# One more tile of embedding rows projected before the expert loop, one fewer behind it

### What is the reference?

```python
h = rms_norm(x, g_ffn)
idx, wts = hier_route(h, w_coarse, b_coarse, w_fine, b_fine)      # two experts per row
x = x + moe_ffn(h, idx, wts, w_e_gate, w_e_up, w_e_down)          # silu(h Wg) * (h Wu) Wd
gate = sigmoid(rms_norm(x, g_ple) @ w_ple_gate)
return x + gate * (p @ w_ple_proj)                                # p: 256 columns per row
```

### What does the change do?

`Q0` becomes 2, so seven tiles are projected within the routing and two behind the loop. The seventh uses banks 6 and 7, where one group of unread products is removed; ScalarE copies the last two of the seven between and after the first slots of the expert loop. The core of the diff:

```diff
-        Q0 = 3
+        Q0 = 2
         NQ = NT - Q0
-        late_banks = [(0, 1), (2, 3), (4, 7)]
+        late_banks = [(0, 1), (2, 3)]
...
         def project_banks(i):
-            return (1, 3) if i % 2 == 0 else (4, 5)
+            return (6, 7) if i == NQ - 1 else (1, 3) if i % 2 == 0 else (4, 5)
...
-            return 16 * (NQ // 2 + (t - Q0) // 2 + 1)
+            return 16 * (len(range(Q0 + (t - Q0) % 2, NT, 2)) + (t - Q0) // 2 + 1)
...  ScalarE
-            for i in range(2, NQ):
+            for i in range(2, NQ - 2):
                 if i + 2 < NQ:
                     p_turned(i + 2)
                 projected(i)
             slots_hi(0, 1)
+            for i in range(NQ - 2, NQ):
+                projected(i)
             slots_hi(1, 2)
...
             nc.scalar.activation(pT_late[:, 0:2 * PLE], bank(2), ACT.Copy).then_inc(s_3pT, 1)
-            nc.scalar.activation(pT_late[:, 2 * PLE:3 * PLE], bank(3, PLE), ACT.Copy).then_inc(s_3pT, 1)
...
-            late_rows(2)
...  TensorE
                 if k == 1:
                     ple_project(4)
+                    p_transpose(6)
...
             ple_project(5)
+            ple_project(6)
             pe.wait_ge(s_tab, 1)
-            pe.wait_ge(s_convs, 1 + 2 * (NQ - 1))
-            idle_products(7, 10)
+            pe.wait_ge(s_convs, 1 + 2 * (NQ - 2))
             slots_turned(0, 16, None)
-            idle_products(7, 9)
+            idle_products(3, 9)
...
-            pe.wait_ge(s_3pT, NQ + 2)
+            pe.wait_ge(s_3pT, NQ + 1)
...
-                    pe.wait_ge(s_convs, 1 + 2 * NQ + 2 * (t + 2))
+                    pe.wait_ge(s_convs, 1 + 2 * NQ + 2 * min(t + 2, Q0))
```

### What did one profiled run look like?

How to read it: one execution, slowest core, us unless ns; L and a number is a source line. 1 busy time by engine, 2 the same in 40 slices (tenths; PEclk the granted TensorE clock), 3 DMA queues, 4 the chain that set the end, 5 groups by cost and what they waited for, 6 DMA issues and landing times.

```text
span 1249.5 us, 18080 instructions
## 1 busy us (share of the span) xinstructions
PE 1208.3 (97%) x6276; PEld 1007.8 (81%) x6276; DVE 924.2 (74%) x953; ACT 705.5 (56%) x866; POOL 406.8 (33%) x397
## 2 busy tenths in 40 slices
PE   7999998999999999899999999999999999999998
PEld 6887987788788888578888888888888888886886
DVE  4222976677793325789999999999999999987452
ACT  4322324565562113367777877787777777765221
POOL 2110017655150000134355435543454445432000
PEclk9999999999999999999999999999999999999999
DMA  6995211111263211489999999999999999985521
GB/s 235 296 271 156 67 42 61 68 37 39 96 217 112 84 59 64 142 322 391 391 373 377 381 372 363 386 376 384 378 399 393 402 397 401 378 332 203 169 99 54
DMA packets 81409, 305.01 MB, mean 244 GB/s; under 512 B 32306, under 2 KB 35074, under 8 KB 53584
## 3 DMA queue, kind: packets, MB, share of 16 engines
q1 hardware_dynamic: 71136, 286.50, 62.3%
q0 software_dynamic: 10224, 17.85, 3.8%
HBM read 281.70 MB, written 42.13 MB: 259 GB/s over the span
## 4 chain that ended last, share of the span: by engine, by line
PE 56%; DVE 2%; ACT 1%; issue 0%; DMA 0%; DVEq 0%; ACTq 0%; POOLq 0%
PE ps L489 17%; PE ps L491 17%; PE ps L490 17%; PE ps L1986 4%; PE ps L1993 1%; ACT whl L1373 0%; DMA mem<-h_rows,mem 0%; DVE mem L1825 0%; DVE whl L454 0%; PE ps L2358 0%; DVE mem L1817 0%; DVE whl L457 0%; DVE mem L1816 0%; DVE mem L1931 0%; DVE mem L1930 0%
## 5 line engine op out<-in xcount | busy, mean ns | idle before, releaser
L454 DVE TENSOR_TENSOR whl<-mem,whl 128x2048 fp32r<-128x2048 f32 x203 | 463.8, 2287 | 27.6 <-ACT whl L1270 20.2
L489 PE MATMUL ps<-whl,ahl 128*128 128x512 f32 x1136 | 447.7, 394 | 1.3 <-ACT mem L1129 0.8
L491 PE MATMUL ps<-whl,ahl 128*128 128x512 f32 x1136 | 436.2, 384 | 0.0
L490 PE MATMUL ps<-whl,ahl 128*128 128x512 f32 x1136 | 435.1, 383 | 0.0
L1270 ACT ACTIVATE whl<-mem 128x2048 fp32r<-128x2048 f32 x198 | 379.9, 1920 | 95.5 <-PE ps L491 95.5
L489 PEld LDWEIGHTS ps<-whl,ahl 128*128 128x128 f32 x1136 | 214.4, 189 | 43.5 <-issue 3.6
L491 PEld LDWEIGHTS ps<-whl,ahl 128*128 128x128 f32 x1136 | 213.3, 188 | 43.4
L490 PEld LDWEIGHTS ps<-whl,ahl 128*128 128x128 f32 x1136 | 214.0, 188 | 39.2
L976 POOL DMA_INDIRECT y_rows<-mem x35 | 94.7, 2705 | 291.5 <-DVE mem L1865 290.7
L1052 ACT ACTIVATE mem<-mem 128x1024 bf16<-128x1024 f32 (+1 forms) x45 | 39.7, 882 | 148.5 <-DVE mem L1774 97.3
L971 POOL DMA_INDIRECT mem<-h_rows,mem x36 | 101.1, 2809 | 66.2 <-DVE mem L1839 34.3
(11 more groups left out here) (241 smaller groups left out, 1308.1 us busy)
## 6 DMA issues: line engine op xcount, KB each, us to landing
mem<-in_w_e_gate SPq DMA_DIRECT2D x66, 1024.0 KB, 7.4
mem<-in_w_e_up SPq DMA_DIRECT2D x66, 1024.0 KB, 7.3
mem<-in_w_e_down SPq DMA_DIRECT2D x66, 1024.0 KB, 7.9
x_parts<-ahl SPq DMA_DIRECT2D x9, 1024.0 KB, 8.3
ahl<-x_parts SPq DMA_DIRECT2D x9, 1024.0 KB, 4.9
mem<-in_x_prompt SPq DMA_DIRECT2D x16, 512.0 KB, 4.6
mem<-y_rows SPq DMA_DIRECT2D x14, 512.0 KB, 5.8
mem<-in_w_in SPq DMA_DIRECT2D x4, 1024.0 KB, 10.9
```

What stands on the lines that cost most here:

```text
L454: return which.tensor_tensor(out, full, hi.bitcast(F32), ALU.subtract)
L489: nc.tensor.matmul(out, act_hi, whl[:, 0, w_at], start=first, stop=False)
L490: nc.tensor.matmul(out, act_hi, whl[:, 1, w_at], start=False, stop=False)
L491: return nc.tensor.matmul(out, act_lo, whl[:, 0, w_at], start=False, stop=last)
```

### How fast was the old version?

| what | value |
|---|---|
| median of 3 runs | 1251.2 us (1250.15 to 1252.18) |
| profiled execution | 1251.55 us, span of its records 1249.5 us |
| TensorE matmul busy | 1208.3 us (97%) |
| VectorE, ScalarE, GpSimd busy | 924.2, 705.5, 406.8 us |
| granted TensorE clock, mean | 0.999 |
| expert loop, first to last product | about 533 to 1124 us |

### What was predicted before the run?

Behind the loop it took VectorE's low parts and expert-row addition as the bound, with new cost in transfers. Gain 0 to 0.3, routing 0 to 0.1, late load 0 to 1: sum -0.3 to +1, likeliest +0.5, 1251.7 us, range 1249.3 to 1255.

### Did it help?

Change in run time: +0.26%.

The changed kernel takes 1254.86 us (median; 1253.76 to 1255.99) where the kernel before takes 1250.95 us in the same comparison: ratio 1.0026, 95% interval [1.0017, 1.0036]. Timed once more, in a later comparison, it gave 1255.88 against 1251.66 us, ratio 1.0036 [1.0022, 1.0051]. By these ratios it is slower by 3.3 to 4.5 us. One of the 15 executions of the kernel before in the later comparison was in a slower state, at 1355.55 us; the ratios leave it out, and without it the median there is 1251.51 us.

What follows compares the result with a forecast made beforehand.

Steps and rivals of the forecast that it cites:

- the strongest way to a slower end: First experts' loads: two stores land late, the chunk comes 5 us late, TensorE stalls 3 us beyond slack: 1254.5 us.
- the seventh projection costs 0 to 0.1 us in the routing: Routing: the seventh tile's 3.5 us replaces unread products, ending near 529.5 just as the gather lands; cost 0 to 0.1 us.
- the projection removed behind the loop gains nothing to speak of: Behind the loop: the 3.5 us removed from TensorE lie off the path; gain of 0 to 0.3 us.
- ScalarE's work ahead of that chunk as the same: Behind the loop: ScalarE's work up to the last gate weight chunk is unchanged, the dropped third pair of copies coming after.
- the load of the last up chunk would be issued some 5 us later than before: First two experts' last load: issue estimated at 543, against 538.3 before, because it queues behind the later stores.
- the slack of 2 us behind it: First experts' last load: VectorE and TensorE have some 2 us of slack after ScalarE wants the chunk near 549.
- 0 to 1 us: First experts' last load: delay remaining after the slack of some 2 us, the forecast's new cost in the transfers.
- about 8 us for the landing: First experts' last load: issued at an estimated 543, it lands at 551 or a little later.
- the clock might fall in the pause: Behind the loop: second danger, TensorE's clock falling in its pause of some 4 us before 1136.2; no size given.

Runs made afterwards that it cites:

- both edits and 17 unread products: Changed kernel with the second expert's last up chunk loaded ahead of the store wait and 17 unread products instead of 4 behind the loop: 1252.42 us, ratio 1.0007.

### Why was the prediction right?

The forecast was a kernel slower by about half a microsecond, 1251.7 us, with 1255 as the upper bound, and more weight on an unchanged time (0.65) than on a slower one (0.25). The measured 1254.86 us lies 0.1 us inside that bound and 3.2 us above the likeliest time; timed once more the kernel took 1255.88 us, outside it. The mechanisms were the right ones, and two sizes were too small, so it is partly luck that the range held. What happened is close to what the forecast called the strongest way to a slower end: a chunk of weights 5 us after its wanted time, TensorE held up for 3 us, 1254.5 us in all. It measured 4.9 and 3.1 us. That way was named with two late stores; only the second of the two landed late.

The main cause of the loss is one late chunk of weights. The second expert's last up chunk is loaded by SyncE behind a wait for the last store of projected rows. ScalarE now copies the tile of that store behind the first slots and behind the store ahead of it, so it is issued 4.8 us later than before; and it takes 7.0 us to land where it took 5.7. ScalarE then stood idle for 4.9 us waiting for the chunk, and the first pass of the expert loop took 20.96 us instead of 17.88. With that one load moved ahead of the wait and nothing else changed, the first pass took 17.88 us and the kernel 1.0012 of before instead of 1.0026 to 1.0036, which is 1.8 to 3.0 us of the 3.3 to 4.5. Side by side, in two kernels that both had more unread products behind the loop, the same move took the time from 1254.76 to 1252.42 us.

The second cause is TensorE's clock. The change takes 3.4 us of products from the stretch behind the loop, and TensorE pauses there for 4.27 us instead of 0.84. In both traces of the changed kernel the granted clock then falls, to 0.79 and 0.57 in a 5 us stretch, and the way from the gate's first transposes to those of its third tile takes 1.06 and 1.89 us longer. Of the two levels, 2.4 and 1.2 GHz, that is a part of the stretch at the lower one. The fall goes with the pause: it is in all four traces with a pause of 4.27 us, that of the kernel before without one of its late projections among them, and in one of the four with a pause of 0.48 to 1.37 us. With the chunk in time and 21 unread products in place of 4, which leave a pause of 0.48 us, the clock stayed at 1.00 there and the kernel took 0.9999 [0.9990, 1.0008] of before.

Point by point:

- That the seventh projection costs 0 to 0.1 us in the routing was right: 9.07 us from the last routing products to the first slot transposes, 9.06 before.
- That the projection removed behind the loop gains nothing to speak of was right: 19.92 us from the last hidden transposes to the gate's first in both kernels. VectorE's low parts of the last weight chunk and the adding of the expert rows set that time. (The forecast took ScalarE's work ahead of that chunk as the same; one copy of 0.38 us is dropped there, and the 19.92 us show no effect of it.) The kernel before with just that projection left out was no faster (1.0009 [1.0000, 1.0018]).
- That the load of the last up chunk would be issued some 5 us later than before was right (543.5 against 538.3 us), and the slack of 2 us behind it too (1.9). The term "0 to 1 us" for what would be left was mis-sized; it measured 2.0 to 3.1 us in three traces. On the kernel before's time base, from which the trace after is 0.9 us ahead, the chunk was put at 543 for its issue and at 551 or a little later for its landing; it was issued at 544.4 and read at 553.9. The first 1.4 us of that are about what the store took longer to land than before, 1.3. The estimate allowed about 8 us for the landing; it took 9.4 behind two down chunks, and 8.7 in the kernel before. The Trainium skill's page "DMA: Bandwidth & Descriptors", section "Queues, rings and completion order", says that each DMA engine takes the descriptors of a ring in their order. The trace agrees as far as it goes: the 256 KB store took 7.0 us with two 1 MB loads issued in the 4 us ahead of it and 5.7 us with one, and the stores of 512 KB, with none in the 5 us ahead, 2.6 to 3.1. That it is the order and not the sharing of the bandwidth, no run here shows.
- That the clock might fall in the pause was named as a danger and given no time in the sum. It was worth 1.1 and 1.9 us in the two traces, and is the second mis-sized term. The Trainium skill's page "TensorE: Matmul & The Clock Gate", section "Part 1: The HAM clock gate", says that the gate's window runs freely, so that the point of a transition varies. The traces agree that it varies: a pause of 1.37 us behind the loop kept 1.00 in one kernel's trace and went to 0.81 in another's.

Open is how the loss divides exactly: the intervals of the ratios are about 1 us wide each way, as large as the clock's share. That the clock costs time is seen in the stretches of the traces; no difference of times shows it alone, the nearest being the kernel before without one late projection, at 1.0009 [1.0000, 1.0018].

### What carries over to other kernels?

One engine that issues all transfers in program order makes every wait in that order a wait of all that stands behind it (here a load stood until 543.1 us behind a store that it did not need): when work is moved so that a store comes later, look for the loads behind its wait, and at when they are wanted. Work that TensorE does while the path waits for another engine costs nothing here, and taking it away can cost time: behind a pause of 4.27 us the clock was down in four traces of four, and the stretch that followed took 1.1 to 1.9 us longer. Fill the pause until little of it is left. Before moving work, measure the distance between two points on either side of it that other engines set: if the work does not stand in that distance, its removal gains nothing.

### What did the runs show of the hardware that was not expected?

The granted clock falls in places that change from execution to execution. In the profiled executions, single stretches of 5 us at 0.66 to 0.83 were found near 135, 195 or 330 us, far from the change and not the same in each trace. In the run with both edits and 17 unread products the clock also fell to 0.80 and 0.86 between 545 and 555 us, after a pause of 2.21 us that all the traces have; there the first pass took 19.52 us with TensorE waiting for nothing. Without the fall that pass took 17.88 us, so it cost 1.6 us, as much as the effects that were measured here. Such falls are likely a part of the spread between executions of one kernel: of the 31 executions of the kernel before, from 1249.3 to 1253.3 us, the 16 with a mean granted clock of 0.998 or more have a median of 1250.8 us, the others 1252.1.
